# Channel sums of four RMS norms in 32-column tiles, and their factor spread over the partitions by 64 small transfers

## Chip, cores and metric

One core of one Trainium2 chip. The metric is the device time of one execution in microseconds (us), median of several runs.

## What is computed

Two transformer-like blocks in float32 on a sequence of 512 tokens by 1024 channels. The change touches only how some RMS norms are computed. Six norms are applied to the residual between the stages, and a seventh is the last norm of the first block:

```python
def _rms_norm(x, w):
    xf = x.astype(jnp.float32)
    y = xf * lax.rsqrt(jnp.mean(xf * xf, axis=-1, keepdims=True) + EPS)
    return (y * w.astype(jnp.float32)).astype(x.dtype)
```

The order of the stages is: norm 0 and the mixer of block one (gated delta rule and retention); norm 1 and the first feed-forward (`ff_a`: up-projection to 2 x 2816 channels, a causal convolution of 3 taps, silu(gate) * value, down-projection); norm 2 and the attention/pooling mixer of block two; norm 3 and the second feed-forward (`ff_b`); norm 4 and the conformer convolution:

```python
def conformer_conv(h, w_pw1, dw_w, dw_b, ln_g, ln_b, w_pw2):
    a, g = jnp.split(h @ w_pw1, 2, axis=-1)
    u = a * jax.nn.sigmoid(g)
    u = causal_dwconv(u, dw_w, dw_b)          # 31 taps
    u = jax.nn.silu(layer_norm(u, ln_g, ln_b))
    return u @ w_pw2
```

and norm 5 with the third feed-forward (`ff_c`).

## The kernel before

**Layout.** Channels lie on the 128 partitions and tokens along the free axis. The residual `res` is 8 chunks of 128 channels by 512 tokens. Matrix products are made in float32 split into a high and a low part: `nh` and `nl` for the activations, `wh` and `wl` for the weights. A *piece* is a weight block of 128 x 1024 (8 chunks of input channels for 128 output channels); its product is 8 x 3 matmuls of 128x512 into one PSUM bank, which the text calls a block.

**Feeding weights.** SyncE (SP) loads a piece into one of 3 `raw` buffers (`raw(s)`, which first waits for the low part of piece s-3). ScalarE (ACT) copies it to `wh` (`feed` of the scalar program, which waits for TensorE to have finished piece s-4), VectorE (DVE) makes `wl` (`feed` of the vector program, semaphore `lo_ready`), and TensorE (PE) waits for `lo_ready` of its piece. So both feeds run four pieces ahead of TensorE: block b of a stage frees the ring slot of piece b+4, and in the vector program `feed` of piece b+4 stands right behind the eviction of block b. Each engine's work is a fixed program order written by hand.

**The norm.** The normalized activations are not formed before the product. `chunk_split` and `chunk_low` make `nh` and `nl` from `res` times the norm's weight only, squares are summed over chunks into `acc` (128 partitions by 512 tokens), TensorE starts with block 0, and after it `token_sums` (line 263) multiplies `acc` with a 128x128 matrix of ones, which gives each partition the sum over all channels. It is a plain float32 matmul, which the trace records as two parts. ScalarE's `root` (line 785) makes exp(-0.5 ln(mean + eps)) of it into `r` (128x512), and VectorE multiplies every evicted block of the stage with `r` (`scaled`, line 1262). Eviction of block 0 therefore waits for `root_done`.

**The conformer stage** (norm 4) has 16 blocks of `pw1`, two for each of 8 chunks `ch`: the gate block and the value block. For each chunk VectorE evicts the gate with `r`, feeds, multiplies the sigmoid of the gate with `r`, evicts the value block into `conf_pad`, feeds again, and then makes ten of the 31 taps (`last_taps`, line 1806, ten scalar_tensor_tensor of 128x512). The other taps are matmuls: SP copies `conf_pad` into `conf_shifted` by 16 transfers of 32 partitions within SBUF (`shift(ch)`, line 1926, right before `raw` of piece 2ch+8, waiting for the eviction of `conf_pad`), and TensorE multiplies it in column tiles of 32 (`taps(ch)`, line 695, for ch-3 after the blocks of ch). At ch = 4, behind `taps(1)`, TensorE makes a sum over `conf_u` of chunk 0 (the pivot), which waits for VectorE's `finish(0)` (line 1815):

```python
        if ch == LAG + 1:
            e.wait_ge(c.taps_used, 1)
            mm(bank[6][:, :], c.ones[:, :], cf.u[:, 0, :], True, True).then_inc(n.give(c.pivot_done), 1)
```

`finish(0)` stands in VectorE's program behind the feeds and taps of chunks 0 to 3. The last chunk's `taps(7)` waits for all 16 transfers of `shift(7)`.

Of the kernel before, what the change touches and what calls it, by code (L numbers as in the profile page):

```python
# [11 lines left out]
ACT = mybir.ActivationFunctionType  # L12
AX = mybir.AxisListType.X

P = 128
S = 512
D = 1024
# [21 lines left out]
Q = 32  # L39
# [73 lines left out]
def names(**members):  # L113
    return namedtuple("Names", members)(**members)


def packs(ch):
# [5 lines left out]

CONV_AT = GROUPS - (2 * FC + DK) - 3 * DK

ROOT_COUNT = {0: 1, 1: 2, 3: 5, 4: 6, 5: 7}
SMALL = 2 * P
COMMON = 3 * DK * S + RAWS * BLK + 2 * RING * BLK + NCOLS + SMALL + 4 * S + DK + TB + 1
# [1 line left out]

SEMS = """cols_ready cols_rest consts_ready mix_ready mask_ready decay_ready even_ready out_stored
 hi_ready lo_ready block_done evac eps_ready vec_step act_step
 nh_ready sq_ready nl_ready acc_done stat_done root_done rcol_done rcol_ready wfe_ready
 sqb_ready accb_done second_sum both_roots
 tap_done conv_done silu_done glu_done ah_ready al_ready
 ea_ready gates_for_act gates_logged rope_done
# [13 lines left out]
def allocate(nc, ctx):  # L150

    def sb(name, shape, dt=F32):
        return ctx.enter_context(nc.sbuf_tensor(name, shape, dt))

    consts = sb("consts", [P, SMALL])
    return names(
        res=sb("res", [P, DK, S]), nh=sb("nh", [P, DK, S], F32R), nl=sb("nl", [P, DK, S], F32R),
        raw=sb("raw", [P, RAWS, BLK]), wh=sb("wh", [P, RING, BLK], F32R), wl=sb("wl", [P, RING, BLK], F32R),
        cols=sb("cols", [P, NCOLS]), consts=consts, ones=consts[:, 0:P], ident=consts[:, P:2 * P],
        acc=sb("acc", [P, S]), r=sb("r", [P, S]), sq=sb("sq", [P, 2, S]), wfe=sb("wfe", [P, DK]), rcol=sb("rcol", [P, TB]),  # L160
        eps=sb("eps", [P, 1]),
        bank=[ctx.enter_context(nc.psum_tensor(f"bank{i}", [P, S], F32)) for i in range(8)],
        raw_ready=[ctx.enter_context(nc.semaphore(f"raw_ready{i}")) for i in range(RAWS)],
        packed=[ctx.enter_context(nc.semaphore(f"packed{i}")) for i in range(KEPT)],
        shifted=[ctx.enter_context(nc.semaphore(f"shifted{i}")) for i in range(KEPT)],
        x_ready=[ctx.enter_context(nc.semaphore(f"x_ready{i}")) for i in range(DK)],
        **{s: ctx.enter_context(nc.semaphore(s)) for s in SEMS})
# [25 lines left out]
def tensor_program(c, m1, ff, m2, cf, e):  # L193
# [69 lines left out]
    def token_sums(i, j=7):  # L263
        vacate(j)
        e.wait_ge(c.acc_done, (DK - 1) * (i + 1))
        mm(bank[j][:, :], c.ones[:, :], c.acc[:, :], True, True).then_inc(n.give(c.stat_done), 1)

    def root_columns(j):

        for t in range(TB):  # L270
            done = mm(bank[j][:, t:t + 1], c.r[0:8, t * P:(t + 1) * P], c.ident[0:8, 0:1], True, True)
        done.then_inc(n.give(c.rcol_done), 1)

    def feed_forward(i):
        base = DK * i
        for b in range(2 * FC):
            take(b % 6)
            piece(b % 6, c.nh, c.nl, range(DK), ready=c.nl_ready if b == 0 else None, base=base)
            if b == 0:
                token_sums(i)  # L280
        low = n.due(c.al_ready, FC) - FC
        for m in range(DK):
            j = (2 * FC + m) % 6
            take(j)
            k0 = 0
            for p, (_, w) in enumerate(DOWN):
                piece(j, ff.yh, ff.yl, range(k0, k0 + w), first=p == 0, last=p == len(DOWN) - 1,
                      ready=c.al_ready if m == 0 else None, base=low)
                k0 += w
# [422 lines left out]
    for ch in range(DK):  # L712
        for w in range(2):
            j = (2 * ch + w) % 4
            take(j)
            piece(j, c.nh, c.nl, range(DK), ready=c.nl_ready if ch == 0 and w == 0 else None, base=4 * DK)
            if ch == 0 and w == 0:
                vacate(4)
                vacate(5)
                token_sums(4)  # L720
        if ch >= LAG:
            taps(ch - LAG)
        if ch == LAG + 1:
            e.wait_ge(c.taps_used, 1)
            mm(bank[6][:, :], c.ones[:, :], cf.u[:, 0, :], True, True).then_inc(n.give(c.pivot_done), 1)
# [31 lines left out]
def scalar_program(c, m1, ff, m2, cf, e):  # L757
# [27 lines left out]
    def root(i):  # L785
# [2 lines left out]
        settle()  # L788
        act(c.r[:, :], c.r[:, :], ACT.Exp, c.root_done, scale=-0.5)

    def chunk_split(i, k):

        name = NORMS[i]
        if i == 2 and k == 0:
            e.wait_ge(c.wfe_ready, 1)
        act(c.nh[:, k, :], c.res[:, k, :], ACT.Copy, c.nh_ready, scale=col(c, name, k) if i != 2 else c.wfe[:, k:k + 1])
        if k >= 3:
            e.wait_ge(c.acc_done, (DK - 1) * i + k - 2)
        act(c.acc[:, :] if k == 0 else c.sq[:, k % 2, :], c.res[:, k, :], ACT.Square, c.sq_ready)
        if i == 2:  # L800
            if k >= 3:
                e.wait_ge(c.accb_done, k - 2)
            act(ff.accb if k == 0 else ff.sqb[k % 2], c.res[:, k, :], ACT.Square, c.sqb_ready, scale=col(c, "final_norm", k))
# [19 lines left out]
    def feed_forward(i, conv, bias):  # L823
        taps, glus, convs = n.made.get(c.tap_done, 0), n.met.get(c.glu_done, 0), n.met.get(c.conv_done, 0)
        lows = n.met.get(c.al_ready, 0)
        blocks = 2 * FC
        for b in range(blocks + 2):
            if b < blocks:
                feed()
                if b == 0:  # L830
                    root(i)
                group()
                if b >= 4:
                    f = (b - 4) // 2
                    if b % 2 == 0:
                        e.wait_ge(c.glu_done, glus + f + 1)
                    else:
                        e.wait_ge(c.al_ready, lows + f + 1)
                kw = dict(bias=col(c, bias, b)) if bias else {}
                act(ff.conv[:, b % 4, :], ff.pad[:, b % 3, TAPS_FF - 1:], ACT.Identity if bias else ACT.Copy, c.tap_done,  # L840
                    scale=col(c, conv, b * TAPS_FF + TAPS_FF - 1), **kw)
            if b % 2 == 1 and b <= blocks:
                e.wait_ge(c.conv_done, convs + b)
                act(ff.conv[:, (b - 1) % 4, :], ff.conv[:, (b - 1) % 4, :], ACT.Silu, c.silu_done)
            if b % 2 == 1 and b >= 3:
                f = (b - 3) // 2
                e.wait_ge(c.glu_done, glus + f + 1)
                act(ff.yh[:, f, :], ff.conv[:, (2 * f + 1) % 4, :], ACT.Copy, c.ah_ready)
        n.due(c.glu_done, FC)
        n.due(c.al_ready, FC)  # L850
        n.due(c.conv_done, blocks)
        residual(i + 1 if i < 5 else None, len(DOWN))
# [300 lines left out]
    for ch in range(DK):  # L1153
        feed()
        if ch == 0:
            root(4)
        q = ch % 2
        group()
        act(cf.gate[:, q, :], cf.gate[:, q, :], ACT.Sigmoid, c.sigmoid_done)
        feed()  # L1160
        group()
        if ch >= KEPT:
            e.wait_ge(c.taps_used if ch - KEPT < 2 else c.u_chunks, ch - KEPT + 1)
        if ch < DK - 1:
            act(cf.y[:, ch % KEPT, :], cf.pad[:, q, TAPS_DW - 1:TAPS_DW - 1 + S], ACT.Identity, c.first_tap,
                scale=col(c, "dw", ch * TAPS_DW + TAPS_DW - 1), bias=col(c, "dw_b", ch))
        else:
            settle()
            act(cf.y[:, ch % KEPT, :], cf.pivot, ACT.Identity, c.first_tap, scale=-1.0, bias=col(c, "dw_b", ch))
        if ch == LAG + 1:  # L1170
            e.wait_ge(c.pivot_done, 1)
            act(cf.pivot, bank[6][:, :], ACT.Copy, c.pivot_ready, scale=1.0 / P)
        if ch == LAG + 2:
            square_u(0)
        if ch >= LAG + 2:
            square_u(ch - LAG - 1)
# [28 lines left out]
def vector_program(c, m1, ff, m2, cf, e):  # L1205
# [60 lines left out]
    def feed_forward(i, conv, last=False):  # L1266
# [5 lines left out]
        for b in range(blocks + 2):  # L1272
            if b < blocks:
                arrive()
                if b == 0:
                    e.wait_ge(c.root_done, ROOT_COUNT[i])
                    settle()
                if b >= 3:
                    e.wait_ge(c.conv_done, convs + b - 2)
                scaled(ff.pad[:, b % 3, TAPS_FF - 1:], b % 6)  # L1280
                feed()
# [568 lines left out]
    for ch in range(DK):  # L1850
        q = ch % 2
        arrive()
        if ch == 0:
            e.wait_ge(c.root_done, ROOT_COUNT[4])
        scaled(cf.gate[:, q, :], (2 * ch) % 4)
        feed()
        e.wait_ge(c.sigmoid_done, ch + 1)
# [53 lines left out]
def sync_program(c, m1, m2, cf, d, out, e):  # L1911
    n = Counts()

    def load(to, src, sem):
        e.dma_start(to, src).then_inc(sem, 16)  # L1915
# [7 lines left out]
    def chunk(k):  # L1923
        load(c.res[:, k, :], d["x"][:, k, :], c.x_ready[k])

    def shift(ch):

        i = ch % KEPT
# [23 lines left out]
    for s in range(3, NPIECES):  # L1952
# [19 lines left out]
        for ch in range(DK):  # L1972
            if s == PIECE_AT[("pw1", 2 * ch + 1)] + 7:
                shift(ch)
        raw(s)
    for k in range(DK):
        e.wait_ge(c.evac, GROUPS - DK + k + 1)
# [224 lines left out]
```

## Time and profile before

| | |
|---|---|
| runs | 1797.79, 1797.87, 1800.3 us; median 1797.87 us |
| profiled execution, span from the first to the last instruction | 1795.0 us |
| TensorE busy | 1767.7 us (98%) |
| TensorE weight loads | 1405.3 us (78%, beside the matmuls) |
| VectorE busy | 1155.6 us (64%) |
| ScalarE busy | 729.0 us (41%) |
| mean granted TensorE clock | 0.998 of full |

The span is of one profiled execution. The page gives busy times by engine, the chain of waits that ended last, groups of instructions by line, and DMA issues with the time to landing. The trace answers the same by stretch of time. Times in a timeline are from the start of the span; the figure in brackets behind a row is the idle time of the engine before it and what ended it. Several like instructions may be merged into one row (`x10`), with the time from the start of the first to the end of the last. SPq is SyncE's sequencer: the duration of a DMA row there is the time to issue it, not to move the data.

### The profile page before, as it was taken

To read this page: it belongs to the slowest core of one execution; us is meant where nothing else is said; L and a number is where in the kernel's file an instruction comes from. 1 tells how busy PE (TensorE), PEld (TensorE's weight loads), DVE (VectorE), ACT (ScalarE), POOL (GpSimd) and SP (SyncE) were. 2 spreads that over 40 slices of the span, in tenths; PEclk is the share of its full clock that TensorE was granted. 3 is DMA by queue.
4 is the path that set the end of the run, shared out by engine and by line. 5 is a ranking of instruction groups with operands and counts; after the bars stand their busy time and mean duration, and the time that the engine had idled before them with its cause. 6 is when DMAs were issued, how large, how long until landed. Compare 5 with 4: busy or idle time off the path is not lost.

```text
span 1795.0 us, 22883 instructions
## 1 busy us (share of the span) xinstructions
PE 1767.7 (98%) x9252; PEld 1405.3 (78%) x9252; DVE 1155.6 (64%) x1685; ACT 729.0 (41%) x1036; POOL 0.2 (0%) x4
## 2 busy tenths in 40 slices
PE   8999989999999999999999999999998999999999
PEld 6877868888888888766788888888764888888887
DVE  5876954777777334667767777533996667777521
ACT  4247524544444333345644444323323544444311
POOL 0000000000000000000000000000000000000000
PEclk9999999999999999999999999999999999999999
DMA  6222101422232323211332222223662222222222
GB/s 243 86 68 71 55 27 42 135 94 94 96 104 77 109 97 105 81 31 36 112 100 100 94 94 96 92 97 103 181 177 87 87 97 99 95 94 97 91 97 79
DMA packets 56089, 171.48 MB, mean 96 GB/s; under 512 B 7848, under 2 KB 8360, under 8 KB 55856
## 3 DMA queue, kind: packets, MB, share of 16 engines
q1 hardware_dynamic: 55984, 170.02, 29.1%
q8 instruction: 73, 1.20, 0.3%
q14 instruction: 32, 0.26, 0.0%
HBM read 159.21 MB, written 2.10 MB: 90 GB/s over the span
## 4 chain that ended last, share of the span: by engine, by line
PE 96%; DVE 2%; ACT 1%; issue 1%; DMA 0%; SPq 0%; DVEq 0%; ACTq 0%
PE bank L200 95%; DVE mixer_arena L1211 1%; PE bank L631 1%; DMA raw<-in_w_in 0%; DVE mixer_arena L1219 0%; ACT wh L763 0%; ACT even_arena L763 0%; DVE wl L1211 0%; DVE res L1211 0%; DVE mixer_arena L1504 0%; DVE mixer_arena L1215 0%; DVE gdn_low_ygl L1211 0%; DVE even_arena L1739 0%; SPq L1915 0%; PE bank L402 0%
## 5 line engine op out<-in xcount | busy, mean ns | idle before, releaser
L200 PE MATMUL bank<-nh,wh 128*128 128x512 f32 x1520 | 601.0, 395 | 8.3 <-DVE nl L1219 8.3
L763 ACT ACTIVATE wh<-raw 128x1024 fp32r<-128x1024 f32 (+2 forms) x310 | 308.8, 998 | 713.8 <-PE bank L200 703.1
L200 PE MATMUL bank<-nh,wl 128*128 128x512 f32 x1520 | 592.3, 390 | 1.2 <-issue 1.2
L200 PE MATMUL bank<-nl,wh 128*128 128x512 f32 x1520 | 592.2, 390 | 0.0
L1211 DVE TENSOR_TENSOR wl<-raw,wh 128x1024 fp32r<-128x1024 f32 (+2 forms) x310 | 355.4, 1147 | 242.9 <-ACT wh L763 242.3
L200 PEld LDWEIGHTS bank<-nh,wh 128*128 128x128 f32 x1520 | 285.7, 188 | 76.7 <-DVE wl L1211 9.0
L200 PEld LDWEIGHTS bank<-nh,wl 128*128 128x128 f32 x1520 | 285.7, 188 | 61.5 <-issue 1.7
L200 PEld LDWEIGHTS bank<-nl,wh 128*128 128x128 f32 x1520 | 285.9, 188 | 60.8 <-issue 2.9
L200 PE MATMUL bank<-ff_yh,wh 128*128 128x512 f32 x528 | 205.4, 389 | 0.0
L200 PE MATMUL bank<-ff_yl,wh 128*128 128x512 f32 x528 | 205.4, 389 | 0.0
L200 PE MATMUL bank<-ff_yh,wl 128*128 128x512 f32 x528 | 205.4, 389 | 0.0
L1219 DVE SCALAR_TENSOR_TENSOR ff_conv<-ff_pad,cols,ff_conv 128x512 f32<-128x512 f32 x264 | 197.6, 748 | 4.6
L1211 DVE TENSOR_TENSOR ff_pad<-bank,r 128x512 f32<-128x512 f32 x132 | 90.9, 688 | 74.1 <-PE bank L200 63.1
L200 PEld LDWEIGHTS bank<-ff_yh,wl 128*128 128x128 f32 x528 | 99.1, 188 | 20.7
L200 PEld LDWEIGHTS bank<-ff_yl,wh 128*128 128x128 f32 x528 | 99.1, 188 | 20.5
L200 PEld LDWEIGHTS bank<-ff_yh,wh 128*128 128x128 f32 x528 | 99.1, 188 | 20.4
L763 ACT ACTIVATE ff_conv<-ff_pad,cols 128x512 f32<-128x512 f32 x132 | 101.7, 771 | 3.0 <-DVE ff_pad L1211 2.8
L1211 DVE TENSOR_TENSOR res<-bank,res 128x512 f32<-128x512 f32 x64 | 44.0, 688 | 82.6 <-PE bank L200 82.5
L1211 DVE TENSOR_TENSOR ff_yl<-ff_conv,ff_yh 128x512 fp32r<-128x512 f32 x66 | 45.8, 693 | 78.8 <-ACT ff_yh L763 78.8
L763 ACT ACTIVATE ff_conv<-ff_conv 128x512 f32<-128x512 f32 x66 | 41.7, 632 | 132.5 <-DVE ff_conv L1219 132.5
L200 PE MATMUL bank<-mixer_arena 32*32 32x16 f32 (+4 forms) x1544 | 67.4, 210 | 2.1 <-DVE mixer_arena L1211 1.1
L200 PEld LDWEIGHTS bank<-mixer_arena 32*32 32x32 f32 (+2 forms) x1544 | 55.4, 123 | 17.1 <-issue 11.4
(183 smaller groups left out, 1428.1 us busy)
## 6 DMA issues: line engine op xcount, KB each, us to landing
raw<-in_ff_a_up SPq DMA_DIRECT2D x44, 512.0 KB, 3.4
raw<-in_ff_b_up SPq DMA_DIRECT2D x44, 512.0 KB, 3.4
raw<-in_ff_c_up SPq DMA_DIRECT2D x44, 512.0 KB, 3.4
raw<-in_w_in SPq DMA_DIRECT2D x32, 512.0 KB, 3.5
raw<-in_pw SPq DMA_DIRECT2D x24, 512.0 KB, 3.7
raw<-in_even_in SPq DMA_DIRECT2D x16, 512.0 KB, 3.4
conf_shifted<-conf_pad SPq DMA_DIRECT2D x112, 66.0 KB, 2.0
raw<-in_ff_a_down_a SPq DMA_DIRECT2D x8, 512.0 KB, 3.4
```

What stands on the lines that cost most here:

```text
L200: return e.matmul(out, lhsT, rhs, start=start, stop=stop, skip_group_check=True)
L631: done = e.transpose(bank[4 + q][:, j * P:(j + 1) * P], m2.p[s % 2][q][:, j * P:(j + 1) * P], c.ident[:, :])
L763: return e.activation(out, in_, func, **kw).then_inc(n.give(sem), 1)
L1211: return e.tensor_tensor(out, a, b, op).then_inc(n.give(sem), 1)
L1219: return e.scalar_tensor_tensor(out=out, in0=a, scalar=s, in1=b, op0=op0, op1=op1).then_inc(n.give(sem), 1)
```

## The change

For norms 1, 3, 4 and 5 the sum of `acc` is made by `token_sums_apart`: four matmuls, one for each block of 128 tokens, each with 32 columns of ones, into partitions 32t to 32t+31 and columns 0 to 127 of bank 7. The four token blocks thus lie under each other, and each sum stands on 32 partitions. `root_apart` makes the factor on 128x128 elements instead of 128x512, into `rpart`, which is part of the buffer `sq`. Since each token's factor must stand on all 128 partitions, SP then copies it by 4 x 4 transfers of 32 partitions by 128 floats (512 bytes a partition) into `r` (`spread_roots`), right before it loads piece 7 of the stage. VectorE waits for all 16 (`root_spread`) instead of `root_done`. Norms 0 and 2 stay as they are. `sq` is also allocated earlier, so that some buffers lie at other addresses.

```diff
+SPREADS = (1, 3, 4, 5)
+SPREAD_AT = {1: PIECE_AT[("ff_a_up", 7)], 3: PIECE_AT[("ff_b_up", 7)], 4: PIECE_AT[("pw1", 7)], 5: PIECE_AT[("ff_c_up", 7)]}
...
+    def token_sums_apart(i, j=7):
+
+        vacate(j)
+        e.wait_ge(c.acc_done, (DK - 1) * (i + 1))
+        for t in range(TB):
+            done = mm(bank[j][t * Q:(t + 1) * Q, 0:P], c.ones[:, 0:Q], c.acc[:, t * P:(t + 1) * P], True, True)
+        done.then_inc(n.give(c.stat_done), 1)
...
+    def root_apart(i):
+
+        e.wait_ge(c.stat_done, n.due(c.stat_done))
+        act(c.rpart, bank[7][:, 0:P], ACT.Ln, c.act_step, bias=c.eps[:, 0:1], scale=1.0 / D)
+        settle()
+        act(c.rpart, c.rpart, ACT.Exp, c.root_done, scale=-0.5)
...
@@ vector program, feed_forward
-                    e.wait_ge(c.root_done, ROOT_COUNT[i])
+                    e.wait_ge(c.root_spread, 16 * TB * NB * (SPREADS.index(i) + 1))
@@ vector program, conformer stage
         if ch == 0:
-            e.wait_ge(c.root_done, ROOT_COUNT[4])
+            e.wait_ge(c.root_spread, 16 * TB * NB * (SPREADS.index(4) + 1))
         scaled(cf.gate[:, q, :], (2 * ch) % 4)
...
+    def spread_roots(i):
+
+        e.wait_ge(c.root_done, ROOT_COUNT[i])
+        for t in range(TB):
+            for b in range(NB):
+                load(c.r[b * Q:(b + 1) * Q, t * P:(t + 1) * P], c.rpart[t * Q:(t + 1) * Q, :], c.root_spread)
...
+        for i in SPREADS:
+            if s == SPREAD_AT[i]:
+                spread_roots(i)
         raw(s)
```

In the callers, `token_sums(i)` and `root(i)` become `token_sums_apart(i)` and `root_apart(i)` in `feed_forward` (norms 1, 3, 5) and in the conformer stage (norm 4).

SP's program at the start of the conformer stage, before the change (`raw<-in_pw` is a weight piece, `conf_packed` the packed taps, `conf_shifted` the 16 transfers of one `shift`):

```order
L1915 DMA raw<-in_ff_b_down_c 128x768
L1915 DMA raw<-in_pw 128x1024 x8
L1915 DMA conf_packed<-in_packed 128x640
L1915 DMA conf_shifted<-conf_pad 32x528 x16
L1915 DMA raw<-in_pw 128x1024 x2
```

And with the change:

```order
L1933 DMA raw<-in_ff_b_down_c 128x768
L1933 DMA raw<-in_pw 128x1024 x7
L1933 DMA r<-sq 32x128 x16
L1933 DMA raw<-in_pw 128x1024
L1933 DMA conf_packed<-in_packed 128x640
L1933 DMA conf_shifted<-conf_pad 32x528 x16
L1933 DMA raw<-in_pw 128x1024 x2
```

Sixteen transfers stand between the seventh and the eighth piece, and all that follows on SP is behind them. In the feed-forward stages the same 16 rows stand between pieces 6 and 7 of the up-projection.

ScalarE's program around norm 4's root, before:

```order
L763 ACTIVATE wh<-raw 128x1024
L763 ACTIVATE r<-bank,eps 128x512
L763 ACTIVATE r<-r 128x512
L763 ACT_TABLE_LOAD
L763 ACTIVATE conf_gate<-conf_gate 128x512
```

and with the change:

```order
L774 ACTIVATE wh<-raw 128x1024
L774 ACTIVATE sq<-bank,eps 128x128
L774 ACTIVATE sq<-sq 128x128
L774 ACT_TABLE_LOAD
L774 ACTIVATE conf_gate<-conf_gate 128x512
```

The two activations stay behind the same weight copy and shrink to a quarter of their columns.

## Rows read from the trace of the kernel before

**Rows 1.** The profile's page: chain of waits that ended last, shares by engine.

```profile
PE 96%; DVE 2%; ACT 1%; issue 1%; DMA 0%; SPq 0%; DVEq 0%; ACTq 0%
```

**Rows 2.** Timeline of PE around norm 4's sum (start us, us, engine, line, op).

```profile
1253.21 0.39 PE L200 MATMUL bank<-nh,wl 128*128 128x512 f32 x1
1253.44 1.02 PE L200 MATMUL bank<-acc,consts 128*128 128x512 f32 x2
...
1254.53 0.40 PE L200 MATMUL bank<-nl,wh 128*128 128x512 f32 x1
```

**Rows 3.** Timeline of PE: a pair of 64-column tiles between two full products.

```profile
773.70 0.32 PE L200 MATMUL bank<-acc,even_arena 128*64 128x128 f32 x1
773.71 0.32 PE L200 MATMUL bank<-even_arena 128*64 128x128 f32 x1
...
773.97 0.27 PE L200 MATMUL bank<-acc,even_arena 128*64 128x128 f32 x1
...
774.08 0.27 PE L200 MATMUL bank<-acc,even_arena 128*64 128x128 f32 x1
...
774.29 0.50 PE L200 MATMUL bank<-nh,wh 128*128 128x512 f32 x1
```

**Rows 4.** Timeline of ACT around norm 4's root.

```profile
1253.70 1.06 ACT L763 ACTIVATE wh<-raw 128x1024 fp32r<-128x1024 f32 x1 [3.24 <-PE bank L200]
1254.66 0.67 ACT L763 ACTIVATE r<-bank,eps 128x512 f32<-128x512 f32 x1
```

**Rows 5.** Tile acc on ACT: duration in ns, min/median/max, two sizes.

```profile
L763 ACT ACTIVATE acc<-bank x8: 366/480/597, 763.8 to 861.3; 128x256 f32<-128x256 f32 x4, 128x512 f32<-128x512 f32 x4
```

**Rows 6.** Timeline of SP: one shift.

```profile
1260.77 10.09 SPq L1915 DMA_DIRECT2D conf_shifted<-conf_pad  x16
```

**Rows 7.** Tile conf_shifted: issue time in ns, min/median/max, and landing.

```profile
L1915 SPq DMA_DIRECT2D conf_shifted<-conf_pad x128: 512/591/1864, 1260.8 to 1367.7; - x128
...
DMA to landing us min/median/max: 2.0/2.0/5.2
```

**Rows 8.** Timeline of DVE: eviction of block 0 behind norm 1.

```profile
339.32 0.69 DVE L1211 TENSOR_TENSOR ff_pad<-bank,r 128x512 f32<-128x512 f32 x1 [3.64 <-ACT r L763]
```

**Rows 9.** Timeline of PE: the first matmul of block 4 behind norm 1.

```profile
353.54 0.39 PE L200 MATMUL bank<-nh,wh 128*128 128x512 f32 x1
```

**Rows 10.** Timeline of DVE: chunk 0 of the conformer stage.

```profile
1256.10 0.69 DVE L1211 TENSOR_TENSOR conf_gate<-bank,r 128x512 f32<-128x512 f32 x1 [4.06 <-ACT r L763]
...
1260.05 0.69 DVE L1211 TENSOR_TENSOR conf_pad<-bank,conf_gate 128x512 f32<-128x512 f32 x1 [1.39 <-PE bank L200]
1261.14 1.23 DVE L1211 TENSOR_TENSOR wl<-raw,wh 128x1024 fp32r<-128x1024 f32 x1 [0.39 <-ACT wh L763]
```

**Rows 11.** Windows of DVE by chunk: length, busy (count), clock, DMA share, GB/s.

```profile
1282.00:1294.00 12.00, 11.65 (x17) 1.00 0.71 206
...
1319.10:1334.70 15.60, 14.55 (x20) 1.00 0.53 157
```

**Rows 12.** Timeline of DVE: finish(0), and the gate of chunk 5.

```profile
1308.38 0.69 DVE L1211 TENSOR_TENSOR conf_u<-bank,conf_y 128x512 f32<-128x512 f32 x1
...
1319.13 0.69 DVE L1211 TENSOR_TENSOR conf_gate<-bank,r 128x512 f32<-128x512 f32 x1 [0.39 <-PE bank L200]
```

**Rows 13.** Timeline of PE: the pivot's sum behind taps(1).

```profile
1312.48 1.12 PE L200 MATMUL bank<-conf_u,consts 128*128 128x512 f32 x2
```

**Rows 14.** Timeline of SP: the last shift.

```profile
1356.99 11.29 SPq L1915 DMA_DIRECT2D conf_shifted<-conf_pad  x16
```

**Rows 15.** Timeline of PE: taps(7).

```profile
1369.79 1.49 PE L200 MATMUL bank<-conf_shifted,conf_packed 128*32 128x512 f32 x12 [1.17 <-issue]
```

**Rows 16.** Windows: length, busy (count) of PE, PEld, DVE, ACT, POOL, granted clock, DMA.

```profile
1380.50:1385.60 5.10, 0.00 (x0) 0.00 (x0) 4.54 (x8) 4.43 (x7) 0.00 (x0) 0.85 0.00 0
1385.60:1391.00 5.40, 5.35 (x13) 4.23 (x14) 5.30 (x9) 4.28 (x7) 0.00 (x0) 0.50 0.00 0
```

**Rows 17.** Tile raw on SP: issue time of a weight piece in ns, min/median/max.

```profile
L1915 SPq DMA_DIRECT2D raw<-in_ff_a_up x44: 327/328/331, 316.2 to 535.7; - x44
```

More of the change, by code:

```diff
@@ L132 @@
  hi_ready lo_ready block_done evac eps_ready vec_step act_step
- nh_ready sq_ready nl_ready acc_done stat_done root_done rcol_done rcol_ready wfe_ready
+ nh_ready sq_ready nl_ready acc_done stat_done root_done root_spread rcol_done rcol_ready wfe_ready
  sqb_ready accb_done second_sum both_roots
@@ L155, in allocate @@
     consts = sb("consts", [P, SMALL])
+    sq = sb("sq", [P, 2, S])
     return names(
@@ L159, in allocate @@
         cols=sb("cols", [P, NCOLS]), consts=consts, ones=consts[:, 0:P], ident=consts[:, P:2 * P],
-        acc=sb("acc", [P, S]), r=sb("r", [P, S]), sq=sb("sq", [P, 2, S]), wfe=sb("wfe", [P, DK]), rcol=sb("rcol", [P, TB]),
+        acc=sb("acc", [P, S]), r=sb("r", [P, S]), sq=sq, rpart=sq[:, 0, 0:P], wfe=sb("wfe", [P, DK]), rcol=sb("rcol", [P, TB]),
         eps=sb("eps", [P, 1]),
@@ L279, in feed_forward @@
             if b == 0:
-                token_sums(i)
+                token_sums_apart(i)
         low = n.due(c.al_ready, FC) - FC
@@ L719, in tensor_program @@
                 vacate(5)
-                token_sums(4)
+                token_sums_apart(4)
         if ch >= LAG:
@@ L830, in feed_forward @@
                 if b == 0:
-                    root(i)
+                    root_apart(i)
                 group()
@@ L1155, in scalar_program @@
         if ch == 0:
-            root(4)
+            root_apart(4)
         q = ch % 2
```

## Prediction

> **What bounds the kernel now.** I read the chain of waits first: TensorE carries 96% of it [rows 1]. So a change pays only what it takes off TensorE's queue or adds as a wait there, and other engines count where TensorE comes to wait for them. Then I read the timelines of all engines behind each of the four norms, since the same edit meets different slack there. Behind a feed-forward norm VectorE idles for microseconds before its first eviction [rows 8]. In the conformer stage it doesn't: from chunk 1 on it works 11.65 of 12.00 us, and later 14.55 of 15.60 us [rows 11]. There a delay of VectorE is carried on, not absorbed. That decides the case.
>
> **TensorE's share of the change.** Matmuls of a product follow each other every 0.23 us (the sum starts that long after the product matmul of 1253.21). From 1253.44 to 1254.53 lie the sum and one product matmul [rows 2], so the sum costs 1.09 - 0.23 = 0.86 us. It becomes four column tiles of 128 tokens, in two parts each. A pair of 64-column tiles starts 0.01 us apart, and the next part of the same tiles 0.11 us later [rows 3]; I take four tiles of 32 as one such group, two parts, 0.22 us. Changing between full and narrow tiles costs too: the last pair starts at 774.08 and the full product only at 774.29, 0.21 where 0.11 is the step [rows 3], 0.10 us, and I take as much on the way in. New cost 0.42 us, saving 0.44 us for each norm. Were the tiles not to overlap, it would be 8 x 0.11 + 0.20 = 1.08 us, a loss of 0.22 us.
>
> **ScalarE.** Ln of 128x512 takes 0.67 us, behind a weight copy that ends at 1254.76, after the sum [rows 4]: the earlier sum brings nothing here. Exp is alike. 256 columns less are 597 - 366 = 231 ns less [rows 5], so 384 less save 0.35 us each. The factor is there 0.7 us earlier.
>
> **The 16 transfers.** No row shows 128-float transfers of 32 partitions within SBUF. The nearest are those of `shift`: also 32 partitions, SBUF to SBUF, also 16 in a row. SP needs 10.09 us for 16, 0.63 each, one issue taking 0.59 [rows 6, 7]; a slow set takes 11.29 us, 0.71 each [rows 14]; the shortest issue is 0.51. A weight piece's issue, 0.33 us [rows 17], with the 0.04 that lie between two issues here, is the lower bound, 0.37; the upper is 0.80, an estimate: 0.71 and as much again as lies between 0.63 and 0.71. I take 0.63, since they are alike in partitions and in both ends; only the bytes differ. The last of 16 starts 9.5 us after the first and lands 2.0 us later [rows 7]. So VectorE is released 9.5 + 2.0 - 0.7 = 10.8 us later than now.
>
> The Trainium skill (SBUF — State Buffer, "The DMA setup-cost knee") speaks against the change, and by more or less than the row, as one reads it: a transfer has a fixed cost of about 2 us, mostly completion, with a setup of about 50 ns and a few hundred ns. By the 50 ns alone 16 transfers would overlap to some 2.8 us; by the rows they take 11.5 us, because SP issues them one by one.
>
> **What waits behind it in the feed-forward stages.** On VectorE, the feed of piece 4 stands behind the waiting eviction; TensorE needs it for block 4. Norm 1 is the tightest: eviction 339.32 + 10.8 = 350.1, then 0.61 to the start of the feed and 1.23 for it [rows 8, 10], so the piece is there at 352.0; block 4 starts at 353.54 - 0.44 = 353.1 [rows 9]. It holds by 1.1 us. Piece 7 on SP is issued behind the 16, about 352, three blocks before its use. Afterwards VectorE and ScalarE have slack in each block and catch up. The cover is those 3 blocks; from an issue of 0.71 us it is gone and each further microsecond is TensorE's. So norms 1, 3, 5 give -3 x 0.44 = -1.3 us.
>
> **The conformer stage.** The gate of chunk 0 is evicted at 1256.10 + 10.8 = 1266.9. Two waits shrink: 1.39 us for block 1 and 0.39 us for a weight copy [rows 10]. The second feed and the ten taps behind it start 10.8 - 1.8 = 9.0 us late. Chunks 1 to 4 have no wait to give up [rows 11], so `finish(0)` ends at 1309.07 + 9.0 = 1318.1 [rows 12]. TensorE wants it at 1312.48 - 0.44 = 1312.0 for the pivot [rows 13]. It stands idle 6.1 us and goes on 1318.1 - 1312.5 = +5.6 us late. Weights for the blocks are there by then, being fed four ahead.
>
> An idle TensorE loses its clock: it stood idle from 1380.5 for 5.1 us, the granted clock was 0.85 in that window and 0.50 in the next 5.4 us, the lower level of 1.2 GHz [rows 16]. Thirteen matmuls took 5.4 us where 13 x 0.23 = 3.0 is the full pace: 2.4 us lost. A stop of 6.1 us should do the same. TensorE is then +8.0 us.
>
> VectorE's own delay shrinks from 9.0 by 0.39 [rows 12] and by some 0.5 in each of chunks 5 to 7, where a window holds 1.05 us without work [rows 11] and I give half of it up: +7.2 us at `conf_pad` of chunk 7. With the clock lost, TensorE's +8.0 decides, and VectorE waits for its blocks as now. `shift(7)` starts when `conf_pad` is evicted [rows 14], and `taps(7)` waits for it [rows 15], already now by 1.17 us. So the stage ends +8.0 us, or +7.2 without the clock's fall. Norm 4's own 0.44 and the shorter root lie inside.
>
> **Sum.** +8.0 - 1.3 = +6.7 us. The profiled execution's span of 1795.0 would be 1801.7. The runs' median stands 2.9 us above the span, for what lies around it; it becomes 1797.9 + 6.7 = 1804.6 us. What a measurement of this kernel can tell from no change is about 0.2%, 3.6 us, so from 1794.3 to 1801.5. Moved addresses of buffers, one semaphore and 64 more issues on SP, which idles most of the time in the feed-forward stages, I cost at nothing: no row ties a time to them; if the 16 transfers collided with others, it would show as (d).
>
> **Rivals.**
>
> (a) *The same chain without the loss of clock.* The pivot's stop comes out shorter than the 5.1 us seen, or falls otherwise. +7.2 - 1.3 = +5.9, 1803.8 us. Chance 0.22; the forecast itself 0.46.
>
> (b) *Cheap issues.* With 0.43 to 0.47 us an issue VectorE is released 15 x 0.16 = 2.4 us sooner, `conf_pad` of chunk 7 is +4.8, sum +3.5: 1801.4 us. At 0.37 it is +3.3 and +2.0: 1799.9 us. For it: the transfers of `shift` carry 528 floats a partition, these 128. Against: weight pieces carry 1024 and are issued faster [rows 17]. Chance 0.15, mostly within 0.2%.
>
> (c) *The spreading is hidden, not slower than before.* One mechanism: the transfers go out almost together, so that the factor is on all partitions some 2.8 us after the root, 2.1 us later than now. VectorE's 1.39 + 0.39 us of waits in chunk 0 absorb nearly all, the pivot (1312.48 against 1309.07 for its input) waits for nothing [rows 12, 13], and only the savings stay: 4 x -0.44 = -1.8, 1796.1 us. It decides while the release is under about 5 us late, an issue under some 0.25 us. Even four sums at no cost at all would give 3.4 us, so faster by over 0.2% needs something I don't see. It is the outcome of the skill's 50 ns (same page), which the row of `shift` contradicts. Chance 0.07.
>
> (d) *Dearer issues or late pieces.* At 0.71 us [rows 14] the release is 11.9 us late; the pivot stop and the clock give +9.1, sum +7.8: 1805.7 us. Beyond that block 4 waits behind each feed-forward norm too: at 0.80 us the release is 13.3 us late, 1.4 us for each of norms 1, 3, 5, and +10.5 at the pivot, sum near +13: 1811 us. Chance 0.07.
>
> (e) *The tiles don't overlap*, so that the sum isn't cheaper: +8.0 + 3 x 0.22 = +8.7, 1806.6 us. Rows 3 speak against it. Chance 0.03.
>
> **Range and chances.** From 1800.0, which takes in most of (b), to 1807.5, which takes in (e) and the mild end of (d). Faster 0.03; same 0.20, from (c), nearly all of (b) and a little of (a); slower 0.77.
>
> **What would show each step.** Sum of `acc` in four narrow tiles starting together, 0.4 us between the product matmuls around it. Sixteen issues `r<-sq` behind each of four norms in 10 us, the last landing after 2 us, and VectorE's idle time before its first eviction longer by 10.8 us. Block 4 of `ff_a` starting without a stop. In the conformer stage VectorE nine microseconds late at the taps of chunk 0 and at `conf_u`; TensorE idle about 6 us before the pivot's sum, and a granted clock of 0.5 behind it; `taps(7)` some 8 us later. I'd be wrong in size if the issue takes another time than 0.63; wrong in kind if TensorE doesn't stop at the pivot, or stops at block 4 of the feed-forward stages.

## The result and the profile after

| | before | after |
|---|---|---|
| median of the runs | 1797.87 us (1796.71 to 1800.3, 5 runs) | 1806.94 us (1806.63 to 1808.95, 5 runs) |
| ratio | | 1.0050, 95% interval 1.0039 to 1.0061 |
| span of the profiled execution | 1795.0 us | 1805.7 us |

Slower by 9.1 us, where 6.7 were forecast and the range ended at 1807.5. Both traces give the start of any matmul, and TensorE carries the chain, so its lateness at landmarks tells where the time went (starts in us; a table made from the two traces):

```
landmark on TensorE                          before     after   later by
first matmul of block 0 behind norm 1        330.87    335.46       4.59
first matmul of block 4 of ff_a              353.54    357.81       4.27
first down-projection matmul of ff_b        1128.32   1132.24       3.92
taps(0) of the conformer stage              1292.52   1296.12       3.60
the pivot's sum                             1312.48   1321.67       9.19
taps(2)                                     1324.46   1335.94      11.48
taps(7)                                     1369.79   1381.05      11.26
first down-projection matmul of ff_c        1672.02   1682.67      10.65
```

Three things stand in it. Each changed norm gives back 0.3 us. The conformer stage costs 7.6 us: 7.9 between taps(0) and taps(2), less the 0.3 that norm 4's sum gives back before. And 4.6 us are lost before norm 1, where no changed instruction has run yet. From the start of block 0 behind norm 1 to the down-projection of `ff_c` the two traces differ by 1347.21 - 1341.15 = 6.1 us. This stretch, called *the stretch* below, serves as a second measure, since it leaves the first mixer out. It isn't free of scatter either: between profiles of the same kernel it differed by 0.2 and 1.0 us.

The sum of norm 4 in the timeline of PE of the changed kernel, which answers to [rows 2]:

```profile
1257.14 0.39 PE L203 MATMUL bank<-nh,wl 128*128 128x512 f32 x1
1257.46 0.42 PE L203 MATMUL bank<-acc,consts 128*32 128x128 f32 x8
1257.81 0.50 PE L203 MATMUL bank<-nh,wh 128*128 128x512 f32 x1
1258.15 0.39 PE L203 MATMUL bank<-nl,wh 128*128 128x512 f32 x1
```

The eight parts overlap as forecast. From 1257.14 to 1258.15 lie the sum and two product matmuls of 0.23 us: 1.01 - 0.46 = 0.55 us, where the old sum took 0.86. Besides the step into the tiles (0.32 in place of 0.23 us) and the one out of them, the step behind the first product matmul is longer too: 0.34 in place of 0.23 us.

ScalarE's root, in its timeline, against [rows 4]:

```profile
1258.59 0.35 ACT L774 ACTIVATE sq<-bank,eps 128x128 f32<-128x128 f32 x1
1258.97 0.31 ACT L774 ACTIVATE sq<-sq 128x128 f32<-128x128 f32 x1
```

SP's issues, in the view of the tile r on SP and in SP's timeline behind norm 4, against [rows 6, 7]:

```profile
L1933 SPq DMA_DIRECT2D r<-sq x64: 507/591/1127, 342.8 to 1459.9; - x64
...
DMA to landing us min/median/max: 1.7/1.8/2.6
```

```profile
1259.30 10.01 SPq L1933 DMA_DIRECT2D r<-sq  x16
```

The median of an issue is 591 ns, as in `shift`, though each partition carries 128 floats instead of 528. VectorE in chunk 0 of the conformer stage, in its timeline, against [rows 10]:

```profile
1270.62 0.69 DVE L1229 TENSOR_TENSOR conf_gate<-bank,r 128x512 f32<-128x512 f32 x1 [14.66 <-DMA r<-sq]
...
1273.09 0.69 DVE L1229 TENSOR_TENSOR conf_pad<-bank,conf_gate 128x512 f32<-128x512 f32 x1
1273.69 1.22 DVE L1229 TENSOR_TENSOR wl<-raw,wh 128x1024 fp32r<-128x1024 f32 x1
```

The wait of 4.06 has become 14.66 us, 10.6 more, and the brackets of 1.39 and 0.39 us are gone. Behind norm 1 VectorE's wait grew from 3.64 to 14.75 us, 11.1 more, and TensorE did not feel it: the low part of piece 4 is ready at 355.62 + 1.21 = 356.8 (timeline of DVE), block 4 starts at 357.81 without a stop (timeline of PE).

```profile
355.01 0.69 DVE L1229 TENSOR_TENSOR ff_pad<-bank,r 128x512 f32<-128x512 f32 x1 [14.75 <-DMA r<-sq]
355.62 1.21 DVE L1229 TENSOR_TENSOR wl<-raw,wh 128x1024 fp32r<-128x1024 f32 x1
```

```profile
357.81 0.39 PE L203 MATMUL bank<-nh,wh 128*128 128x512 f32 x1
```

And the pivot, in the timelines of DVE and PE, against [rows 12, 13], with the windows around it:

```profile
1320.92 0.69 DVE L1229 TENSOR_TENSOR conf_u<-bank,conf_y 128x512 f32<-128x512 f32 x1
```

```profile
1321.67 2.07 PE L203 MATMUL bank<-conf_u,consts 128*128 128x512 f32 x2 [5.51 <-DVE conf_u L1229]
```

```profile
1314.00:1321.60 7.60, 2.16 (x23) 0.39 (x12) 7.32 (x10) 1.58 (x2) 0.00 (x0) 0.88 0.62 166
1321.60:1326.50 4.90, 4.83 (x9) 3.15 (x10) 4.70 (x7) 1.41 (x2) 0.00 (x0) 0.50 0.95 325
1326.50:1332.00 5.50, 5.50 (x26) 4.52 (x25) 5.29 (x9) 1.15 (x2) 0.00 (x0) 1.00 0.51 123
```

The row of DVE shows no idle time before `finish(0)`: VectorE works and is late. TensorE idles 5.51 us and names VectorE's `conf_u` as what ended it. In the next window the granted clock is 0.50, the lower of the two levels (1.2 GHz), and then full again. From the pivot to taps(2) the lateness grows by another 2.3 us for that.

The time before norm 1 shows in the windows of the first mixer, the changed kernel first, the kernel before second:

```profile
240.00:248.00 8.00, 7.03 (x242) 5.31 (x244) 3.22 (x8) 1.26 (x2) 0.00 (x0) 0.79 0.02 4
265.00:268.50 3.50, 3.50 (x64) 2.47 (x66) 0.35 (x1) 2.92 (x5) 0.00 (x0) 0.51 0.27 80
```

```profile
240.00:248.00 8.00, 7.02 (x274) 5.66 (x274) 3.66 (x9) 0.63 (x2) 0.00 (x0) 1.00 0.02 4
262.00:275.00 13.00, 12.56 (x200) 10.58 (x200) 5.47 (x9) 6.82 (x12) 0.00 (x0) 1.00 0.17 51
```

There TensorE runs small tiles of 32 columns between full products, with pauses of 1 to 2 us. Its granted clock fell twice in the one execution and not in the other, though the pauses are alike (1.80, 0.97 and 1.45 us against 1.22, 0.98 and 1.45). The falls are not all of the 4.6 us: before the first of them TensorE is already 1.2 us late (239.25 against 238.08, where the first of these pauses ends).

### The profile page after: what moved, and what is told of

Same layout as the page of the kernel before. It is cut to its first block, busy times and chain, and to the rows that moved or that the text cites. A ratio compares the mean times of both kernels' runs of the same rounds, so it can differ in the third digit from the quotient of the medians.

```text
span 1805.7 us, 22995 instructions
## 1 busy us (share of the span) xinstructions
PE 1771.9 (98%) x9276; PEld 1407.2 (78%) x9276; DVE 1151.1 (64%) x1685; ACT 726.2 (40%) x1036; POOL 0.2 (0%) x4
## 3 DMA queue, kind: packets, MB, share of 16 engines
q8 instruction: 74, 1.21, 0.3%
## 4 chain that ended last, share of the span: by engine, by line
PE 95%; DVE 3%; ACT 1%; issue 1%; DMA 0%; SPq 0%; DVEq 0%; ACTq 0%
PE bank L203 94%; DVE conf_y L1237 1%; DVE mixer_arena L1229 1%; PE bank L642 1%; DVE wl L1229 0%; DMA raw<-in_w_in 0%; DVE mixer_arena L1237 0%; ACT wh L774 0%; ACT even_arena L774 0%; DVE conf_gate L1229 0%; DVE res L1229 0%; DVE mixer_arena L1522 0%; DVE mixer_arena L1233 0%; DVE gdn_low_ygl L1229 0%; DVE even_arena L1757 0%
```

## Experiments

### Does the place of sq cost the time before norm 1?

`layout_only` is the kernel before with `sq` allocated as in the change; `old_place` is the change with `sq` where it was.

```diff
@@ layout_only, against before
     consts = sb("consts", [P, SMALL])
+    sq = sb("sq", [P, 2, S])
...
-        acc=sb("acc", [P, S]), r=sb("r", [P, S]), sq=sb("sq", [P, 2, S]),
+        acc=sb("acc", [P, S]), r=sb("r", [P, S]), sq=sq,
```

> The kernel before, with the buffer sq allocated right behind consts as in the change, and nothing else. Result so far: the change costs 9.1 us, of which the traces place 7.6 in the conformer stage and -0.3 at each of three norms; 4.6 us more lie in the first mixer, before any changed instruction, where the granted clock fell twice in the profile of the changed kernel and not in that of before. Theory A (the mixer's clock falls are chance from execution to execution, and differ for no reason of the change): same time as before, within 1 us, the profile may or may not show the falls. Theory B (the moved buffers cause them): 2 to 4.6 us slower than before, with the falls at about 244 and 265 us in its profile.

Measured: ratio 1.0000 (0.9991 to 1.0010), and its profile shows the clock fall twice in the first mixer. The stretch takes 1340.5 us, 0.6 less than before, though it runs the same instructions there.

> The whole change, but sq stays where it was allocated before. Theory A: as the change, 9 us slower than before. Theory B (layout): 6.5 us slower than before, 2.4 less than the change.

Measured: 1.0032 (1.0022 to 1.0042), 5.8 us over before (7.2 by the medians); the stretch 1346.5 us, 5.4 over before. Its mixer had both falls too. I then ran both kernels once more:

> The change itself once more. Its first five runs stand 9.1 us over the kernel before, its profile places 6.1 us of that behind norm 1 and the rest in the first mixer, where the clock fell twice; old_place, the same but for where sq lies, is 5.8 us slower by the ratio of the runs. If the mixer's falls are chance: ratio about 1.003 to 1.004, near old_place. If they belong to the change together with the moved buffers: 1.005 again, with falls in the mixer in the profile.

Measured: 1.0045 (1.0031 to 1.0060), stretch 1347.4 us, block 0 behind norm 1 at 337.58 us, with a long fall of the clock in the mixer.

> old_place once more, on the same chip as change_again. Chance: the two agree within 1.5 us. Otherwise: 2 us or more below change_again.

Measured: 1.0036 (1.0023 to 1.0050), stretch 1347.6 us, block 0 behind norm 1 at 332.83 us, with no fall there.

So the moved buffer alone costs nothing, and the falls come in kernels with and without the change. Behind norm 1 the change costs 6 us with either place of `sq`. Theory B as stated fell. But the change as it stands was 2 us above `old_place` both times by the medians (1806.9 against 1804.9, then 1807.5 against 1805.1), which was the sign set against chance, and eight of its ten runs lie above the highest of the sixteen of `old_place`, 1806.38. The stretch doesn't show this difference, so it lies mostly in the first mixer. The intervals of the ratios overlap and no mechanism was found: chance alone looks unlikely, a cause isn't shown. Nor is the clock all of it: `old_place_again`, without a fall in the mixer, still comes to norm 1 2.0 us later than before, and of the 6.7 us by which `change_again` is late there, 3.4 arise near the very start, ahead of any fall: ScalarE makes norm 0's root at 31.2 instead of 27.8.

### Which norm costs?

```diff
@@ without_norm4
-SPREADS = (1, 3, 4, 5)
+SPREADS = (1, 3, 5)
@@ norm4_alone
-SPREADS = (1, 3, 4, 5)
+SPREADS = (4,)
...
-                token_sums_apart(i)
+                (token_sums_apart if i in SPREADS else token_sums)(i)
```

(The roots and VectorE's waits follow `SPREADS` in the same way.)

> The change at norms 1, 3 and 5 alone; norm 4 keeps its sum over 512 columns and its root. Theory (VectorE's delay costs only in the conformer stage): 1.0 us faster than before (3 x 0.33), block 4 of each feed-forward stage starts without a stop. Rival (the spreading costs a little everywhere, off the profiled run): 1 to 3 us slower.

> The change at norm 4 alone. Theory: 7.6 us slower than before, TensorE idle about 5.5 us before the pivot's sum, granted clock 0.5 behind it, taps(7) about 7.6 us later. Rival: if the three other norms carry part of the loss, under 6 us.

Measured: without norm 4 the ratio is 0.9989 (0.9980 to 0.9998), the stretch 1339.6 us, 1.5 less than before. Norm 4 alone gives 1.0039 (1.0024 to 1.0055), 7.0 us, and a stretch of 1348.1 us, 7.0 more. Its timeline of PE:

```profile
1317.36 2.07 PE L203 MATMUL bank<-conf_u,consts 128*128 128x512 f32 x2 [5.58 <-DVE conf_u L1229]
```

The whole loss is norm 4's, and the three others gain: 1.0 us was said, 2.0 came by the ratio and 1.5 by the stretch.

### Is it the wait, the issues on SP, or the changed sums?

`waited_alone` keeps the old sums and roots and adds 64 transfers of the same shape, for which VectorE waits; in `unwaited` it doesn't. (In both, ScalarE waits for a norm's transfers before it writes `acc` for the next, long after they have landed.)

```diff
@@ waited_alone and unwaited, against before, in the sync program ahead of raw(s)
...
+        e.wait_ge(c.root_done, ROOT_COUNT[i])
+        for t in range(TB):
+            for b in range(NB):
+                load(c.acc[b * Q:(b + 1) * Q, t * P:(t + 1) * P], c.r[t * Q:(t + 1) * Q, t * P:(t + 1) * P], c.root_spread)
@@ waited_alone only, in the vector program
                     e.wait_ge(c.root_done, ROOT_COUNT[i])
+                    e.wait_ge(c.root_spread, 16 * TB * NB * (SPREADS.index(i) + 1))
```

> The kernel before with its sum over 512 columns and its root over 512 columns, and beside that 16 transfers of the same shape at each of the four norms, which copy parts of r into the then unused acc; VectorE waits for them. It costs the wait and the issues without any saving. Theory (the wait is all): VectorE released 11.6 us late, TensorE stops at the pivot and loses its clock, 8 to 9 us slower than before.

> As waited_alone, with the same 64 transfers at the same places of SyncE's program, but VectorE waits only for root_done, as before. Theory (only VectorE's wait costs; SyncE has room): same as before within 1 us, although shift(0) starts 5 to 6 us later. Rival (SyncE's queue, full in the conformer stage, carries the delay to shift(7)): 3 us or more slower, taps(7) waits longer than 1.2 us.

Measured: `waited_alone` 1.0042 (1.0028 to 1.0056), 7.5 us, stretch 1348.1, 6.9 more than before. `unwaited` 0.9996 (0.9987 to 1.0005), stretch 1340.3. In SP's timeline of `unwaited` the same 16 issues stand ahead of SP's work behind norm 4:

```profile
1256.90 10.01 SPq L1921 DMA_DIRECT2D acc<-r  x16
1266.95 0.58 SPq L1921 DMA_DIRECT2D raw<-in_pw  x1
1267.58 0.43 SPq L1921 DMA_DIRECT2D conf_packed<-in_packed  x1
1268.05 7.50 SPq L1921 DMA_DIRECT2D conf_shifted<-conf_pad  x12
```

`shift(0)` starts at 1268.05, 7.3 us later than the 1260.77 of [rows 6] (in the changed kernel, where it must also wait for the late `conf_pad`, at 1273.80); and in the timeline of PE `taps(7)` waits less than in [rows 15]:

```profile
1370.21 1.88 PE L202 MATMUL bank<-conf_shifted,conf_packed 128*32 128x512 f32 x13 [0.71 <-issue]
```

So SP's queue has room for 16 more issues at each norm, and what costs is that VectorE waits for their end. `waited_alone` came out 1 us under its forecast: VectorE was released 11.3 us late instead of 11.6, and from the pivot to taps(7) TensorE's lateness grew by only 1.3 us, where the change's grew by 2.1; its fall of the clock was shorter, about 5 us against 6.

### Is the stop at the pivot the loss, or its sign?

```diff
@@ pivot_later, against the change
-        if ch == LAG + 1:
-            e.wait_ge(c.taps_used, 1)
-            mm(bank[6][:, :], c.ones[:, :], cf.u[:, 0, :], True, True).then_inc(n.give(c.pivot_done), 1)
...
+            if ch == LAG + 2 and w == 0:
+                e.wait_ge(c.taps_used, 1)
+                mm(bank[6][:, :], c.ones[:, :], cf.u[:, 0, :], True, True).then_inc(n.give(c.pivot_done), 1)
```

> The whole change, but TensorE's pivot sum is made behind block 10 instead of before it, so that TensorE has 5.4 us of work while VectorE's finish(0) is late. Theory A (the lateness is carried by VectorE, TensorE's stop and loss of clock at the pivot are only its sign): no stop over 1 us and no clock of 0.5 near 1320 us, but taps(7) still 6.5 to 7 us later than before, since VectorE has nothing to give up; 5.5 to 6.3 us slower than before (old_place gave 7.2). Theory B (the stop at the pivot with its clock is the loss): within 1 us of before.

Measured: 1.0032 (1.0021 to 1.0044), 5.8 us, stretch 1348.2, 7.1 more than before. There is no stop at the pivot, and VectorE is just as late at `finish(0)`, 8.6 us. After it VectorE gives up more than was said. This kernel enters the conformer stage at the time of before, within 0.1 us, so the rows can be compared as they stand: at `conf_pad` of chunk 7 it is 6.3 us late. Timelines of DVE, of the kernel before first, of `pivot_later` second:

```profile
1356.27 0.69 DVE L1211 TENSOR_TENSOR conf_pad<-bank,conf_gate 128x512 f32<-128x512 f32 x1
```

```profile
1316.99 0.69 DVE L1229 TENSOR_TENSOR conf_u<-bank,conf_y 128x512 f32<-128x512 f32 x1
1362.53 0.69 DVE L1229 TENSOR_TENSOR conf_pad<-bank,conf_gate 128x512 f32<-128x512 f32 x1
```

TensorE now runs ahead and stops at taps(7) for the transfers of `shift(7)`. Timeline of PE, then windows:

```profile
1375.67 2.79 PE L203 MATMUL bank<-conf_shifted,conf_packed 128*32 128x512 f32 x12 [5.77 <-issue]
```

```profile
1369.00:1375.60 6.60, 0.91 (x12) 0.00 (x0) 4.80 (x7) 2.50 (x3) 0.00 (x0) 0.91 0.45 112
1375.60:1381.00 5.40, 5.33 (x28) 1.59 (x32) 0.00 (x0) 0.00 (x0) 0.00 (x0) 0.50 0.24 89
```

The stop moved, and with it the fall of the clock. Theory B fell: without the stop at the pivot the loss stays. Theory A holds in kind, and two sizes in it were off: taps(7) is 5.9 us later and not 6.5 to 7, and the clock is lost at the new place as well, which it had not said. The two errors go against each other, so that the time agreed by luck in part.

### What makes the 10 us: issues, or transfers?

```diff
@@ two_queues, against the change: SP issues t = 0, 1, and in the scalar program behind the root
+        settle()
+        for t in (2, 3):
+            for b in range(NB):
+                e.dma_start(c.r[b * Q:(b + 1) * Q, t * P:(t + 1) * P], c.rpart[t * Q:(t + 1) * Q, :]).then_inc(c.root_spread, 16)
...
@@ two_via_dram, against the change
-        for t in range(TB):
-            for b in range(NB):
-                load(c.r[b * Q:(b + 1) * Q, t * P:(t + 1) * P], c.rpart[t * Q:(t + 1) * Q, :], c.root_spread)
+        load(d["factors"][at], c.rpart[0:P:Q, :], c.root_out)
+        e.wait_ge(c.root_out, 16 * (at + 1))
...
+        load(c.r[:, :], bass.AP(row.tensor, row.offset, [[0, P], [1, S]]), c.root_spread)
```

> The whole change, with the 16 transfers of each norm issued half by SyncE and half by ScalarE. Theory A (the price is the issuing one by one on one queue, 0.63 us each): both issue 8 at 0.63 at the same time, VectorE is released 5.1 us sooner, TensorE waits under 1 us at the pivot, and the kernel is 1 to 2 us slower than before. Rival (the descriptor generation is shared, and the two take turns): the last lands as late as with one queue, 7 us slower. A rival on the landing (the transfers themselves take the 10 us): also 7 us slower, with short issues that land late.

Measured: 0.9995 (0.9986 to 1.0004), stretch 1341.0. The timelines of SP and of ACT's queue behind norm 4:

```profile
1256.02 4.95 SPq L1937 DMA_DIRECT2D r<-sq  x8
```

```profile
1256.03 5.29 ACTq L811 DMA_DIRECT2D r<-sq  x8
```

Two queues issue side by side at 0.62 and 0.66 us each, without slowing one another by more than 6%. The result is better than the 1 to 2 us of loss expected: the stop at the pivot is 0.79 us and no clock is lost.

> The whole change, but the factor goes out to all partitions by 2 dependent transfers in place of 16: one of 4 rows of 128 floats into DRAM, and, when it has landed, one that reads these 512 floats into all 128 partitions. Theory (the price is the number of issues): two landings of 2 to 2.5 us in a row, VectorE released about 4 us late instead of 10.9, which the 1.8 us of its waits in chunk 0 and the 3.7 us of TensorE's distance to the pivot cover; 1 us faster than before to the same, and 7 us faster than the change. Rival (any trip by DMA costs the same here): as slow as the change.

Measured: 0.9998 (0.9988 to 1.0008), stretch 1338.7 us. Timelines of SP and DVE:

```profile
1256.06 0.50 SPq L1933 DMA_DIRECT2D factors<-sq  x1
1257.63 0.33 SPq L1933 DMA_DIRECT2D r<-factors  x1
```

```profile
1260.96 0.69 DVE L1229 TENSOR_TENSOR conf_gate<-bank,r 128x512 f32<-128x512 f32 x1 [8.24 <-DMA r<-factors]
```

Two transfers that follow each other through DRAM need 4.9 us in all, where sixteen within SBUF need 11.3. Of the 2.4 us by which its stretch is shorter than before, about 1 us is a shorter fall of the clock behind the layer norm's stop (0.52 for 3.4 us, where [rows 16] have 0.50 for 5.4), which nothing in the edit explains; the rest is the savings.

### Where does the cover in the feed-forward stages end?

```diff
@@ more_transfers, against without_norm4: 8 transfers more; VectorE's count of them is raised to 24
...
+        for t in range(2):
+            for b in range(NB):
+                load(c.acc[b * Q:(b + 1) * Q, t * P:(t + 1) * P], c.rpart[t * Q:(t + 1) * Q, :], c.root_spread)
```

> The change at norms 1, 3 and 5 alone, with 24 transfers each instead of 16 (8 more, into the then unused acc), and VectorE waits for all 24. Theory (the feed-forward norms cost nothing only because block 4 comes 1.0 us after its weights are ready): released 5.1 us later, block 4 of each stage stops for about 4.1 us, 12 - 1 = 11 us slower than before, and up to 7 us more where the clock is lost in the three stops. Rival (the feed-forward stages have far more room than that): within 1 us of before.

Measured: 1.0105 (1.0092 to 1.0119), 18.9 us. Timeline of PE at block 4 of `ff_a`, and the windows around it:

```profile
353.42 0.39 PE L203 MATMUL bank<-nh,wl 128*128 128x512 f32 x1
357.66 0.80 PE L203 MATMUL bank<-nh,wh 128*128 128x512 f32 x1 [3.85 <-DVE wl L1233]
```

```profile
353.40:357.60 4.20, 0.41 (x2) 0.00 (x0) 1.82 (x3) 1.09 (x2) 0.00 (x0) 0.93 0.06 14
357.60:364.00 6.40, 6.34 (x15) 5.05 (x16) 5.32 (x8) 5.67 (x7) 0.00 (x0) 0.51 0.48 164
```

The stop is where and as long as said: 357.66 - 353.42 - 0.23 = 4.0 us. It takes the clock with it. In the other two feed-forward stages TensorE stops for 4.17 and 3.90 us; behind the last the clock fell 1 us later and for 3.4 us only. The loss is at the upper end of what was said, 11 us and up to 7 for the clock: eight transfers more at each norm turned a gain into a loss of 19 us.

## Why the prediction was right, and where it was off

**The chain was right in each link.** Issue 0.63 us each (10.01 us for 16, against 10.09 of `shift`); VectorE released 10.6 us late instead of 10.8; the brackets in chunk 0 used up; `finish(0)` late by 8.6 us, forecast 9.0 (1320.92 - 1308.38, less the 3.9 by which TensorE came late into the stage); TensorE idle 5.51 us instead of 6.1; the clock at 0.50 behind it, 2.3 us instead of 2.4; no stop at block 4 of the feed-forward stages, with a cover of 1.0 us (forecast 1.1). `without_norm4`, `waited_alone` and `unwaited` show that this chain is the whole of what is lost behind norm 1.

**The sum of the terms came out near its measure.** Over the stretch the change costs 6.1 to 6.2 us in its two profiles and 5.4 to 6.4 in those of `old_place`, where 6.7 were forecast. By terms: the conformer stage took 11.48 - 3.92 = 7.6 us at taps(2), which with norm 4's 0.3 inside is 0.4 under the 8.0. The three sums gave 0.3 us each and not 0.44, 0.4 us the other way. The way into the tiles was right (0.09 us for 0.10). What the term left out is the second step on the way out, 1257.81 to 1258.15, 0.11 us: I had read only up to the first product matmul behind the tiles. The last 0.5 us are a shorter wait at taps(7), 0.95 for 1.17 us, and a fall of the clock behind the layer norm that was some 0.3 us cheaper in this execution. The forecast holds none of the latter two.

**One branch was mis-sized, and the stop hid it.** VectorE's own delay was to shrink from 9.0 to 7.2 us at `conf_pad` of chunk 7. `pivot_later`, where TensorE doesn't hold VectorE up, has 8.6 and 6.3, so VectorE gave up 2.3 us there and not 1.8. The forecast was safe from this only because TensorE's +8.0 with the clock lost decided.

**The median is 2.4 us above the forecast for another reason.** Behind norm 1 the change costs 0.6 us less than forecast; the excess lies before it. The profiled execution of before was a low one, with no fall of the clock in the first mixer: its span is 2.9 us under the median, where time and span of one execution lie 1.8 us apart in the later runs. 28 executions of before on one chip ran from 1795.75 to 1802.88. The forecast also put moved addresses of buffers at nothing. `layout_only` bears that out for the move alone. But with `sq` at its old place the changed kernel has medians of 1804.9 and 1805.1, next to the forecast of 1804.6, and with `sq` moved 1806.9 and 1807.5. So the 2 us go with that term, on ten runs against sixteen, and their cause stays open. The time lay 0.6 us inside the end of the range, which had been drawn for dearer issues and for tiles that don't overlap; that it took in this excess is luck.

**The rivals.** (a), without the fall of the clock, did not occur: the clock fell in each of the seven profiles with a stop of 5.5 to 5.9 us at the pivot or at taps(7). Its price of +7.2 was also too high, as `pivot_later` shows: +5.9 at taps(7). (b) and (c), cheap or overlapping issues, were excluded by the 591 ns. The Trainium skill (SBUF — State Buffer, "The DMA setup-cost knee") names a setup of about 50 ns and a few hundred ns beside; the 50 ns by themselves, by which (c) was priced, are not what a queue needs for one issue here: 0.63 us. Its fixed cost of about 2 us agrees with the landing of 1.8. The outcome of (c), a hidden spreading, came only in other kernels, with half the issues a queue or two transfers in all. (d) did not occur. `more_transfers` made its condition, a release so late that block 4 waits, with stops of 4 us and a clock lost at each; the stops of 1.4 us that (d) priced were not run. (e) did not occur.

## What to carry to other kernels

Cost a chain of transfers by the queue's time for each issue, not by bytes or by the landing, and ask what the waiting engine has queued behind its wait. The same delay of 10.6 us cost nothing behind three norms and over 7 us behind the fourth: look at how full the waiting engine's windows are for the following stages, since a full engine hands a delay on to the end. Each stop of TensorE of 3.9 to 5.9 us here cost its own length and, behind it, a fall of the clock to 0.50 that lasted 3 to 7 us, and moving the stop elsewhere moved both.

## What the runs showed of the hardware

- A transfer within SBUF of 32 partitions costs the issuing queue 0.59 us by the median, with 128 floats a partition (`after`) and with 528 (`before`). In `two_via_dram` the one that brings 4 rows from SBUF into DRAM took 0.50, and the one that reads these 512 floats from DRAM into 128 partitions 0.33 us with a landing of 3.1.
- SP's and ScalarE's queues issue at the same time at nearly full rate each: 8 in 4.95 and 8 in 5.29 us (`two_queues`).
- Four column tiles of 32 overlapped, eight parts within 0.42 us, and two steps of the product matmuls behind them were 0.1 us longer each (`after`).
- TensorE idle for 4.0 us (`more_transfers`) was followed by 6.4 us at a granted clock of 0.51; idle for 0.79 and 1.71 us (`two_queues`), 0.95 (`after`) and 1.17 (`before`) it was followed by none. Behind the layer norm's stop of 5.2 us, which every kernel here has, the fall differed from execution to execution: in `two_via_dram` it was over after 3.4 us, in `before` after 5.4. In the first mixer the clock fell in `old_place`, behind pauses of 1.29 and 1.45 us, and not in `old_place_again`, the same kernel, behind 1.75 and 1.45.
